# Weights stored block by block, and the modulation vector formed by multiply and add on GpSimd

**Profile.** How to read it: one execution, slowest core, us unless ns; L and a number is a source line. 1 busy time by engine, 2 the same in 40 slices (tenths; PEclk the granted TensorE clock), 3 DMA queues, 4 the chain that set the end, 5 groups by cost and what they waited for, 6 DMA issues and landing times.

```text
span 4502.9 us, 47572 instructions
## 1 busy us (share of the span) xinstructions
PE 3906.7 (87%) x19519; PEld 3232.7 (72%) x19519; DVE 2039.4 (45%) x3405; ACT 1238.5 (28%) x1911; POOL 349.2 (8%) x404
## 2 busy tenths in 40 slices
PE   7699998998498899999995996688987679999997
PEld 5577876877277788878784775578886468877875
DVE  5555254255454432433334544444455444444542
ACT  3133233233323322322223221212211222233321
POOL 1000000000000000000000000333332000000000
PEclk9889989899799999999997996799999789999998
DMA  4411112121254444434333212100001332234332
GB/s 109 81 56 55 48 51 62 44 59 46 90 181 138 157 126 123 139 116 130 97 103 112 75 64 79 59 20 20 20 10 41 111 107 80 85 108 122 102 94 70
DMA packets 419259, 381.45 MB, mean 85 GB/s; under 512 B 15854, under 2 KB 344291, under 8 KB 419044
## 3 DMA queue, kind: packets, MB, share of 16 engines
q1 hardware_dynamic: 395732, 301.65, 22.3%
q0 software_dynamic: 23312, 76.77, 5.7%
HBM read 323.63 MB, written 54.72 MB: 84 GB/s over the span
## 4 chain that ended last, share of the span: by engine, by line
PE 53%; DVE 10%; DMA 5%; ACT 3%; issue 2%; POOL 2%; POOLq 0%; SPq 0%; DVEq 0%; ACTq 0%
PE bank L1664 31%; PE bank L1745 13%; PE bank L1669 8%; DMA x<-scratch_x 2%; POOL C L1650 1%; DVE x L2257 1%; PE bank L1675 1%; DVE acc L2319 1%; DVE wlo L2085 1%; DMA x<-in_x_dram 1%; DVE bank L2254 1%; ACT whi L1863 1%; DVE T L2432 1%; DMA conv<-scratch_conv 0%; DVE A L2412 0%
## 5 line engine op out<-in xcount | busy, mean ns | idle before, releaser
L2085 DVE TENSOR_TENSOR wlo<-raw,whi 128x1024 fp32r<-128x1024 f32 (+1 forms) x421 | 504.1, 1202 | 1026.0 <-ACT whi L1863 1025.0
L1664 PE MATMUL bank<-half_hi,whi 128*128 128x512 f32 x1664 | 666.4, 401 | 30.9 <-DVE wlo L2085 16.7
L1664 PE MATMUL bank<-half_hi,wlo 128*128 128x512 f32 x1664 | 662.2, 398 | 0.0
L1664 PE MATMUL bank<-half_lo,whi 128*128 128x512 f32 x1664 | 661.3, 397 | 0.0
L1863 ACT ACTIVATE whi<-raw 128x1024 fp32r<-128x1024 f32 (+1 forms) x421 | 433.4, 1035 | 597.9 <-PE bank L1745 290.7
L1664 PE MATMUL bank<-h_hi,whi 128*128 128x512 f32 x1024 | 416.4, 407 | 3.0 <-DVE h_lo L2211 1.6
L1664 PE MATMUL bank<-h_hi,wlo 128*128 128x512 f32 x1024 | 410.0, 400 | 0.0
L1664 PE MATMUL bank<-h_lo,whi 128*128 128x512 f32 x1024 | 408.6, 399 | 0.0
L1664 PEld LDWEIGHTS bank<-half_hi,whi 128*128 128x128 f32 x1664 | 316.7, 190 | 105.4 <-DVE wlo L2085 18.1
L1664 PEld LDWEIGHTS bank<-half_lo,whi 128*128 128x128 f32 x1664 | 316.6, 190 | 73.8 <-issue 0.5
L1664 PEld LDWEIGHTS bank<-half_hi,wlo 128*128 128x128 f32 x1664 | 315.7, 190 | 71.9
(11 more groups left out here) (359 smaller groups left out, 5863.1 us busy)
## 6 DMA issues: line engine op xcount, KB each, us to landing
raw<-in_w_in_dram SPq DMA_DIRECT2D x92, 512.0 KB, 3.9
raw<-in_w_ffn_in_dram SPq DMA_DIRECT2D x88, 512.0 KB, 5.4
raw<-in_w_up_dram SPq DMA_DIRECT2D x88, 512.0 KB, 3.8
raw<-in_w_mod_dram SPq DMA_DIRECT2D x48, 512.0 KB, 3.9
raw<-in_w_ffn_out_dram SPq DMA_DIRECT2D x44, 512.0 KB, 3.8
raw<-in_w_down_dram SPq DMA_DIRECT2D x44, 512.0 KB, 3.4
scratch_x<-x POOLq DMA_DIRECT2D x24, 512.0 KB, 3.0
x<-scratch_x SPq DMA_DIRECT2D x24, 512.0 KB, 3.8
```

Source lines behind the costliest of these rows:

```text
L1664: done = pe.matmul(out, lhsT, rhs, start=n == 0, stop=n == len(terms) - 1)
L2085: dve.tensor_tensor(st.lo, st.raw, st.hi.bitcast(F32), ALU.subtract).then_inc(sems["weight_dve"], 1)
```

**Old kernel.**

- time, median of 3 runs: 4504.81 us (4497.71 to 4510.28)
- the profiled execution's own time, its span: 4504.68 us, 4502.9 us
- busy: TensorE matmul, VectorE, ScalarE, GpSimd: 87%, 45%, 28%, 8%
- chain that ended last: PE 53%, DVE 10%, DMA 5%
- DMA packets: 419259, of which 344291 from 512 B to under 2 KB
- mean DMA rate: 85 GB/s

**Computes.**

```python
def swiglu_ffn(h, w_ffn_in, w_ffn_out):          # first block; hidden width 2816
    gate, up = jnp.split(h @ w_ffn_in, 2, axis=-1)
    return (jax.nn.silu(gate) * up) @ w_ffn_out
...
def layer(x, ctx, c, c_ctx, rows, update_ctx, w_mod, b_mod, ...):     # second block; w_mod is 1024 x 6144
    sh1, sc1, gt1, sh2, sc2, gt2 = modulation(c, w_mod, b_mod)
    csh1, csc1, cgt1, csh2, csc2, cgt2 = modulation(c_ctx, w_mod, b_mod)
    hx = rms_norm_2(x, g_pre_mix) * (1 + sc1) + sh1
    hc = rms_norm_2(ctx, g_pre_mix) * (1 + csc1) + csh1
    ...
```

**Change tried.** All weights are laid out ahead of the launch so that each 512 KB block is contiguous, 4 KB to a partition. Before, a block of 128 columns was read in pieces of 512 B, and a block of 512 columns in pieces of 2 KB.

The modulation's weights now come as blocks of 2 x 128 rows by 512 columns. GpSimd multiplies each 128x512 half by the condition's value of its row (a per-partition scalar) and adds the product to an accumulator; the first four groups of 512 columns do this for both conditions, the other eight for one. After four blocks an accumulator holds a group; TensorE then sums it over the partitions (128x128 of it against a column of 1/1024), and VectorE multiplies by 1024 and adds the bias. 4 of the 48 blocks stay in the mixing outputs, 44 stand ahead of the gate block in the feed-forward's 44 steps.

```diff
     def modulate(self):
...
         block = self.weights_take("mod")
-        b, st = self.project("mod", "mod", 2, [(block.hi[:, k, :], self.context[:, k, :]) for k in range(KD)],
-                             [block.ready, self.context_ready], dve=1, dst=self.mod[:, j, :],
-                             shift=self.v_b_mod[:, j:j + 1].to_broadcast([P, 2]))
-        self.weights_done(block, st.full)
-        self.release(b, st.dve_done)
-        self.mod_ready = [st.dve_done]
+        pair = (0, 1) if c < 2 * KD // 4 else (0,)
+        acc = [self.acc[m][(self.mods - 1) // 4 % len(self.acc[m])] for m in pair]
+        st = self.add("mod", "mod", pool=4 * len(pair), ready=latest(block.ready, self.context_ready), first=kp == 0,
+                      acc=[x[:, :] for x in acc], before=None if kp == 0 else self.mod_last,
+                      free=latest(*[self.acc_free[x.name] for x in acc]) if kp == 0 else [],
+                      terms=[[(m, block.hi[:, k, :], self.context[:, 2 * kp + k, m:m + 1]) for m in pair] for k in range(2)], tmp=self.mod_tmp[:, :])
+        self.mod_last = st.pool_done
+        self.weights_done(block, self.mod_last)
+        if kp == KD // 2 - 1:
+            self.mod_full.append((c, pair, acc, self.mod_last))
+
+    def modulation_sums(self):
+        while self.mod_full:
+            c, pair, acc, acc_done = self.mod_full.pop(0)
+            b, bank_free = self.take()
+            y = self.bank[b][:, 0:8].rearrange("p (j m) -> p j m", m=2)
+            st = self.add("mod_sum", "modsum", dve=1, bank_free=bank_free, full=self.full(b), acc_done=acc_done,
+                          sums=[(y[:, j, m:m + 1], acc[m][:, j * P:(j + 1) * P], self.mean[:, 0:1]) for j in range(4) for m in pair],
...
             for j in range(KF):
+                self.modulation_sums()
+                self.modulate()
                 gate = self.weights_take(names[0])
...
-                self.modulate()
...
+        elif kind == "mod":
+            done, n = sems["mod_pool"], st.pool
+            for token in latest(st.ready, st.free):
+                w.wait_ge(*token)
+            if st.before:
+                w.wait_ge(*st.before)
+            for k, terms in enumerate(st.terms):
+                for m, weight, column in terms:
+                    if st.first and k == 0:
...
+                    else:
+                        pool.tensor_scalar(st.tmp, weight, column, None, ALU.mult).then_inc(done, 1)
+                        w.wait_ge("mod_pool", n + 1)
+                        pool.tensor_tensor(st.acc[m], st.acc[m], st.tmp, ALU.add).then_inc(done, 1)
+                    n += 2
+                    w.wait_ge("mod_pool", n)
...
 def column_blocks(w, name, cols, k=KD, width=P):
 
-    return [(name, w.rearrange("(k p) n -> p k n", p=P)[:, :, c:c + width], k, width, True) for c in cols]
+    return [(name, w[c // P].rearrange("p (k n) -> p k n", k=k), k, width, True) for c in cols]
...
-    mod = a["w_mod_2"][0].rearrange("(k p) n -> p k n", p=P)
-    mods = [("mod", mod[:, :, j * P:(j + 1) * P], KD, P, False) for j in range(6 * KD)]
-    for _ in range(2):
+    mods = [("mod", a["t_mod"][k // 2, c].rearrange("p (k n) -> p k n", k=2), 2, HALF, False) for c in MOD_ORDER for k in range(0, KD, 2)]
+    for half in range(2):
         for j in range(KD):
...
-            plan.append(mods.pop(0))
+            if half == 1 and j % 2:
+                plan.append(mods.pop(0))
...
         for j in range(KF):
-            plan += column_blocks(w_in, names[0], [j * P]) + column_blocks(w_in, names[1], [FFN + j * P])
             if between:
                 plan.append(between.pop(0))
+            plan += column_blocks(w_in, names[0], [j * P]) + column_blocks(w_in, names[1], [FFN + j * P])
```

More of the change, by code:

```diff
@@ L449, in setup @@
             self.vec[:, 3, CONV5 * 12 + n * KD:CONV5 * 12 + (n + 1) * KD] for n in range(4))
-        self.mods, self.mod_ready = 0, []
+        self.mods, self.mod_ready, self.mod_full = 0, [], []
     def setup_turns(self, rows, tap_rows):
@@ L476, in modulate @@
             return
-        j = self.mods
+        c, kp = divmod(self.mods, KD // 2)
+        c = MOD_ORDER[c]
         self.mods += 1
         block = self.weights_take("mod")
-        b, st = self.project("mod", "mod", 2, [(block.hi[:, k, :], self.context[:, k, :]) for k in range(KD)],
-                             [block.ready, self.context_ready], dve=1, dst=self.mod[:, j, :],
-                             shift=self.v_b_mod[:, j:j + 1].to_broadcast([P, 2]))
-        self.weights_done(block, st.full)
@@ new lines, in modulate @@
+        self.mod_last = st.pool_done
[9 more added lines that the diff above has]
+                          sums=[(y[:, j, m:m + 1], acc[m][:, j * P:(j + 1) * P], self.mean[:, 0:1]) for j in range(4) for m in pair],
+                          mean_ready=self.mean_ready, dst=self.mod[:, 4 * c:4 * c + 4, 0:len(pair)], y=y[:, :, 0:len(pair)],
+                          shift=self.v_b_mod[:, 4 * c:4 * c + 4].unsqueeze(2).to_broadcast([P, 4, len(pair)]))
+            self.release(b, st.dve_done)
+            for x in acc:
+                self.acc_free[x.name] = [st.full]
+            self.mod_ready = [st.dve_done]
@@ L487, in modulated_gain @@
     def modulated_gain(self, col, gain, index, n):
-        st = self.add("mod_gain", "mod", dve=n, ready=self.mod_ready, gain=gain,
+        st = self.add("mod_gain", "modsum", dve=n, ready=self.mod_ready, gain=gain,
                       pairs=[(col[:, m, :], self.mod[:, index * KD:(index + 1) * KD, m]) for m in range(n)])
@@ L792, in first_mix_outputs @@
         assert self.cursor == end
+        self.acc = [[self.place(f"mod_acc{i}", [P, HALF])] for i in range(2)]
+        self.mod_tmp = self.place("mod_tmp", [P, HALF])
+        self.acc_free = {x.name: latest(free) for group in self.acc for x in group}
+        self.after_mod = self.cursor
         self.add("row_load", src=broadcast(a["g_post_mix"], D), dst=gain[:, :], free=latest(free), sem="in_gain")
@@ L1643, in pool_program @@
             pool.tensor_tensor(st.m["vb"][:, :, :], st.v3, st.vb_scale, ALU.mult).then_inc(done, 1)
+        elif kind == "mod":
[9 more added lines that the diff above has]
+                        w.wait_ge("mod_pool", n + 1)
+                        pool.tensor_copy(st.acc[m], st.tmp).then_inc(done, 1)
+                    else:
+                        pool.tensor_scalar(st.tmp, weight, column, None, ALU.mult).then_inc(done, 1)
+                        w.wait_ge("mod_pool", n + 1)
+                        pool.tensor_tensor(st.acc[m], st.acc[m], st.tmp, ALU.add).then_inc(done, 1)
+                    n += 2
+                    w.wait_ge("mod_pool", n)
         elif kind == "prep_first":
@@ L1693, in tensor_program @@
         elif kind in ("glu_gate", "glu_up", "gate", "v", "qk", "conv_out_mm", "attn_out_mm", "ffn_gate", "ffn_up", "ffn_side",
-                      "z", "qkv", "pool", "pool_mix", "conv_mean", "mod"):
+                      "z", "qkv", "pool", "pool_mix", "conv_mean"):
             for token in st.ready:
@@ L1699, in tensor_program @@
             product(st.y, st.terms).then_inc(sems[st.full[0]], 1)
+        elif kind == "mod_sum":
+            w.wait_ge(*st.acc_done)
+            for token in latest(st.bank_free, st.mean_ready):
+                w.wait_ge(*token)
+            for y, acc, column in st.sums:
+                done = product(y, [(acc, column)])
+            done.then_inc(sems[st.full[0]], 1)
         elif kind == "toep":
@@ L2115, in vector_program @@
             dve.tensor_tensor(st.lo, st.src4, st.hi.bitcast(F32), ALU.subtract).then_inc(done, 1)
-        elif kind == "mod":
+        elif kind == "mod_sum":
             w.wait_ge(*st.full)
-            dve.tensor_tensor(st.dst, st.y, st.shift, ALU.add).then_inc(sems["mod_dve"], 1)
+            dve.scalar_tensor_tensor(st.dst, st.y, float(D), st.shift, ALU.mult, ALU.add).then_inc(sems["modsum_dve"], 1)
         elif kind == "mod_gain":
@@ L2122, in vector_program @@
             for col, scale in st.pairs:
-                dve.scalar_tensor_tensor(col, scale, 1.0, st.gain, ALU.add, ALU.mult).then_inc(sems["mod_dve"], 1)
+                dve.scalar_tensor_tensor(col, scale, 1.0, st.gain, ALU.add, ALU.mult).then_inc(sems["modsum_dve"], 1)
         elif kind == "glu_up":
@@ L2547 @@
 GATES_BEHIND = (0, 1, 1, 3)
+MOD_ORDER = (4, 0, 1, 2, 3, 5, 6, 7, 8, 9, 10, 11)
 def gates_behind(g, pair):
@@ L2555, in column_blocks, with by_columns, by_rows, laid_out @@
 def column_blocks(w, name, cols, k=KD, width=P):
-    return [(name, w.rearrange("(k p) n -> p k n", p=P)[:, :, c:c + width], k, width, True) for c in cols]
+    return [(name, w[c // P].rearrange("p (k n) -> p k n", k=k), k, width, True) for c in cols]
 def row_blocks(w, name, c0, k_all):
-    return [(name, w.rearrange("(k p) n -> p k n", p=P)[:, k:k + 2, c0:c0 + HALF], 2, HALF, True)
-            for k in range(0, k_all, 2)]
```

(69 more changed lines are left out.)

**Outcome.** The kernel now needs 2.4% more time.

The changed kernel took 4615.5 us (4610.0 to 4623.1), the kernel before 4507.6 us beside it: a ratio of 1.024 (95% interval 1.023 to 1.026), slower by 108 us. The profiled execution's span was 4616.0 us, against 4502.9.

A forecast was written before the change was run, and what follows sets the result against it. TensorE was taken to set the time in the first feed-forward. From 4505 us: -91 modulation, +15 column sums, +22 loop, +10 stalls, -15 layout, given as 4441; forecast 4438 us, range 4385 to 4490.

The forecast's parts named there:

- the loop through the one raw buffer: Feed-forward steps for both conditions: next modulation fetch waits for GpSimd; 11 to 12.5 us a step, 22 us in the sum.
- stalls at the starts of the halves: Stalls at the start of each half of the first feed-forward, put at perhaps 10 us.
- The multiply's price: GpSimd's one-input multiply, put at about half of a two-input operation's 1.04 to 1.30 us; a block some 7 to 8 us.
- its slow case: Multiplies cost as much as additions and VectorE slows them: 16 us a step, about 4525 us; slower had 0.07.
- what TensorE gains: Modulation leaving TensorE takes off 91 us, 61 in the feed-forward and 30 in the mixing outputs; column sums add 15.
- the layout: Contiguous weight blocks shorten waits for weights in the mixing stages and at the start, by perhaps 15 us in all.
- 30 us from the modulation there: In the mixing outputs, the part of the 91 us that modulation leaving TensorE was to save.
- TensorE's step of 10.3 us: Feed-forward step time on TensorE, taken as 227 / 22, against which the loop's 11 to 12.5 us was set.
- The 1.9 us for a modulation block: TensorE's cost of one modulation block, from (269 - 227) / 22 in the feed-forwards; 48 of them make 91 us.

**Why the prediction was wrong.**

The prediction was 4438 us (4385 to 4490), faster with 0.82, slower with 0.07. The kernel took 4615.5 us, against 4507.6 before.

**The main cause.** A modulation block's raw buffer is now released by GpSimd, and the next modulation block, with the gate block queued behind it, is fetched only then. That cost time in two places. In the first feed-forward's first half this loop takes 18.2 us a step, of which GpSimd's products are 14.3 us, where TensorE needs 11.2 us; TensorE runs out of weights. And at the start of each half GpSimd comes to its first block only behind the last stores of residual rows: TensorE stood idle there for 35.3 and 28.1 us, against 7.8 and 6.5 us before. With the same products on GpSimd, but the raw buffer free as soon as the block had landed, the kernel took 4510.6 us: 105 of the 108 us lost on balance are gone (the two starts fell to 12.5 and 13.4 us), though VectorE and GpSimd slowed each other as before (a split took 1.53 us, against 1.23 us in the kernel before).

**The step that failed: the size of what GpSimd's hold on the buffer costs.** The prediction saw the loop through the one raw buffer, and named stalls at the starts of the halves; it put the loop at 11 to 12.5 us a step, 22 us in all, and the stalls at 10. The mechanism was right, and both sizes were too small. The two halves became 135 us longer although, by the prediction's own prices, a net 47 us of matmuls had left them; so they lost some 180 us where 32 were allowed. By estimates from the steps, starts and runs: about 110 in the loop (16 steps of 18 us in place of 11.2), 49 at the starts, 30 at the group starts, which overlap a little. The buffer freed at landing gave 105 of them back; TensorE then still waited 39 us for GpSimd at the sums of the first half, and 26 us at the two starts. Four errors of the prediction stand behind it, told in turn.

**The multiply's price.** It was put at about half of a two-input operation, an estimate that no row showed. It took 1.57 us undisturbed and 2.08 us on average, more than the addition (1.29 and 1.37 us): one input less made it no cheaper. Four products, each a multiply and an addition, and their semaphores are 14 us, not 7 to 8. With the multiply written as a two-input product, which takes 1.04 us, the kernel took 4558.5 us, and with a copy of 0.61 us in the multiply's place 4531.7 us. So this price accounts for up to 84 us, and not for all. The Trainium skill, page "GPSIMD Engine Reference", section "4.1 Engine selection", calls one-input operations there roughly line-rate; this form's 1.57 us, against 1.04 us for a two-input product, doesn't agree, and the measurement decides.

**The stalls at the starts of the halves.** The prediction allowed "perhaps 10" for them; they cost 49 us more than before. They don't hang on the multiply's price alone: with one product of each block left on GpSimd, TensorE still stood idle for 29.8 and 25.1 us, and with the copy in the multiply's place for 31.1 and 25.5.

**Not priced: GpSimd and VectorE hold each other up.** A multiply that met two of VectorE's splits took 3.47 us; the splits went from 1.23 to 1.44 us in the mean. In the step with that multiply this is 1.9 of the 14.3 us. The Trainium skill, page "SBUF — State Buffer", section "Who interferes with whom", says that a VectorE instruction with two SBUF inputs contends with a GpSimd instruction that reads SBUF, and that of two such the one that issues first has the shared ports for its whole length while the other is blocked; the trace agrees in part: that multiply took 1.9 us more than the undisturbed 1.56, but it was held through both splits, though it began at 1634.40 and the second split only at 1635.31. The prediction held this only in its slow case (16 us a step, 4525 us), and that was still short of 18.2 us.

**Not priced: the group starts.** After four blocks GpSimd may not begin the next group before TensorE has summed the last one, and that sum stands behind a step's matmuls. A group start in the second half is 18.0 us against 11.7 us of the other steps. With the accumulators used in turn, the kernel took 4579.1 us, 36 less, 25 of them in the second half and 5 in the first. This loss goes with the length of GpSimd's work: with one product of each block left, TensorE stood idle for only 1.4 to 1.8 us at the first half's group starts, and not at all at the second half's.

**Too large: what TensorE gains.** 91 us were taken off it and 15 put back, a net of 76. With most of GpSimd's work left out the kernel took 4478.8 us, 13 us under the 4491.6 us of the new layout alone: in the feed-forward the starts of the halves (54.9 us of idle time against 13.6) ate what the matmuls had freed. In the changed kernel the stages ahead of the feed-forward became 23 us shorter, 10 of them by the layout alone; the prediction had 30 us from the modulation there.

**Slips in the working.** The terms add up to 4446 us, not 4441. TensorE's step of 10.3 us came from dividing 227 us by 22, but that stretch holds 960 matmuls, 20 steps of 48; the matmuls start 0.23 us apart, 11.2 us a step. This made the loop look dearer against TensorE than its forecast length would have been, so it isn't what failed. The 1.9 us for a modulation block came from stretches with unlike counts of matmuls and is right by luck: the first half had 12 blocks more than the second and took 295.3 us against 274.0, 1.8 us each.

**Right: the layout.** With the contiguous blocks alone the kernel took 4491.6 us against 4503.3, 12 us less, where 15 were forecast.

**What to carry to other kernels.**

Work moved to an idle engine keeps its cost if that engine becomes the one that releases a buffer in a shared ring: count a step of the ring as fetch plus the slowest user's work, with that engine's durations measured for the very form of the operation, and compare it with the step of the engine that sets the end. Ask too what stands ahead of the first block in that engine's program, for the buffer is held until it gets there. Here the buffer's release was worth 105 us, more than any cheaper form of the multiply (57 and 84 us); a copy of the block, another raw buffer or a ring of its own for the slow user would be ways to it, and none was run. An accumulator that is handed between two engines wants a second one, or each waits for the other's queue.

**What the runs showed of the hardware that was not expected.**

- On GpSimd, for 128x512 float32: a product with a per-partition scalar 1.57 us undisturbed, the same product with the column spread along the row as a second input 1.04 us, an addition 1.25 to 1.29 us, a copy 0.61 us.
- A GpSimd multiply that began while VectorE ran two splits back to back took 3.47 us; VectorE's split grew from 1.23 to between 1.44 and 1.53 us in the mean.
- Reading weights in pieces of 4 KB in place of 512 B and 2 KB cut the DMA packets from 419259 to 114744, but the median landing of a 512 KB block only from 3.9 to 3.6 us (first stage, modulation) and, with the layout alone, from 5.4 to 4.6 us (first feed-forward; 5.2 in the changed kernel).
- With TensorE waiting in every step, its granted clock over the first half fell from 0.99 to 0.87, and a matmul's mean duration rose from 398 to 432 ns.
